# Modulation sums moved from VectorE to TensorE for the first blocks, and the order of the first splits

**Trace summary.** One profiled execution on the slowest core, in us unless ns is written; L12 is line 12 of the kernel. 1 busy time (PEld: TensorE's weight loads), 2 busy tenths in 40 slices (PEclk: granted clock), 3 DMA queues, 4 the chain that ended last, 5 costly groups with the idle time before them and its releaser, 6 DMA issues.

```text
span 1323.7 us, 15694 instructions
## 1 busy us (share of the span) xinstructions
PE 1294.2 (98%) x5745; PEld 1067.3 (81%) x5745; DVE 943.4 (71%) x1126; ACT 633.5 (48%) x880; POOL 308.1 (23%) x182
## 2 busy tenths in 40 slices
PE   6999999999999999999999999999999999999997
PEld 4877788888887888888888878887888888888886
DVE  6889887878878787685678796768667556335555
ACT  6465556564646464523365554244244233223654
POOL 0034443634524332030300022131232130000000
PEclk8999999999999999999899999999999999999998
DMA  9912142323232341597748212222222222853563
GB/s 308 318 48 78 54 132 63 101 84 111 68 112 76 104 132 49 197 358 241 232 156 255 72 32 64 96 64 64 96 64 64 96 64 87 310 191 111 162 222 126
DMA packets 152864, 174.15 MB, mean 132 GB/s; under 512 B 7180, under 2 KB 115924, under 8 KB 152788
## 3 DMA queue, kind: packets, MB, share of 16 engines
q1 hardware_dynamic: 152788, 173.15, 41.2%
HBM read 143.76 MB, written 29.36 MB: 131 GB/s over the span
## 4 chain that ended last, share of the span: by engine, by line
PE 88%; DVE 9%; issue 1%; ACT 1%; DMA 1%; SPq 0%; DVEq 0%; ACTq 0%
PE psum L2102 29%; PE psum L2104 28%; PE psum L2103 28%; DVE X L1458 1%; PE psum L2228 1%; DVE w_lo L1368 1%; DMA whole_x<-in_x 1%; PE psum L2426 1%; DVE X L1464 1%; DVE w_lo L1391 0%; DVE w_lo L1383 0%; DVE macc L1483 0%; DVE win L1935 0%; DVE d_lo L1953 0%; DVE bufs L1602 0%
## 5 line engine op out<-in xcount | busy, mean ns | idle before, releaser
L2102 PE MATMUL psum<-X,w_hi 128*128 128x512 f32 x1396 | 548.0, 393 | 7.3 <-DVE bufs L1420 2.1
L2104 PE MATMUL psum<-X,w_lo 128*128 128x512 f32 x1396 | 544.7, 390 | 0.0
L2103 PE MATMUL psum<-X,w_hi 128*128 128x512 f32 x1396 | 544.4, 390 | 0.0
L2102 PEld LDWEIGHTS psum<-X,w_hi 128*128 128x128 f32 x1396 | 262.8, 188 | 65.8 <-issue 7.6
L2104 PEld LDWEIGHTS psum<-X,w_lo 128*128 128x128 f32 x1396 | 262.7, 188 | 55.5
L2103 PEld LDWEIGHTS psum<-X,w_hi 128*128 128x128 f32 x1396 | 262.9, 188 | 54.3 <-issue 0.5
L1368 DVE TENSOR_TENSOR w_lo<-raw,w_hi 128x1024 fp32r<-128x1024 f32 (+2 forms) x98 | 104.5, 1068 | 134.5 <-ACT w_hi L857 134.2
L857 ACT ACTIVATE w_hi<-raw 128x1024 fp32r<-128x1024 f32 (+2 forms) x98 | 89.7, 916 | 190.9 <-PE psum L2104 163.6
L880 ACT ACTIVATE w_hi<-ssum 128x512 fp32r<-128x512 f32 x140 | 87.1, 626 | 112.5 <-PE psum L2104 81.1
L814 POOL TENSOR_TENSOR ssum<-ssum,raw 128x512 f32<-128x512 f32 x35 | 58.1, 1659 | 330.9 <-DVE w_lo L1391 330.9
L1391 DVE TENSOR_TENSOR w_lo<-ssum,w_hi 128x512 fp32r<-128x512 f32 x140 | 117.2, 843 | 24.5 <-ACT w_hi L880 23.8
(11 more groups left out here) (242 smaller groups left out, 1839.8 us busy)
## 6 DMA issues: line engine op xcount, KB each, us to landing
raw<-in_hy_w_in SPq DMA_DIRECT2D x48, 512.0 KB, 5.1
raw<-in_pool_w_in SPq DMA_DIRECT2D x32, 512.0 KB, 5.4
bufs<-y_dram SPq DMA_DIRECT2D x48, 256.0 KB, 4.0
whole_x<-y_dram SPq DMA_DIRECT2D x48, 256.0 KB, 3.5
aux<-in_mod_w SPq DMA_DIRECT2D x16, 512.0 KB, 3.9
y_dram<-bufs SPq DMA_DIRECT2D x16, 512.0 KB, 2.7
raw<-in_hy_w_out SPq DMA_DIRECT2D x16, 512.0 KB, 5.1
raw<-in_mod_w SPq DMA_DIRECT2D x16, 512.0 KB, 5.4
```

The source lines that it names most:

```text
L2102: nc.tensor.matmul(out_, whi, xhi, start=first, stop=False, skip_group_check=check)
L2103: nc.tensor.matmul(out_, whi, xlo, start=False, stop=False, skip_group_check=check)
L2104: return nc.tensor.matmul(out_, wlo, xhi, start=False, stop=last, skip_group_check=check)
```

**Starting point.**

| what | value |
|---|---|
| median of 3 runs | 1323.42 us (1321.74 to 1324.26) |
| the profiled execution's own time | 1325.57 us |
| its span | 1323.7 us |
| TensorE (PE) busy | 1294.2 us, 98% of the span |
| VectorE (DVE) busy | 943.4 us, 71% |
| ScalarE (ACT) busy | 633.5 us, 48% |
| PE busy, first slice of 33.1 us / the next | 6 tenths / 9 tenths or more |
| DMA rate in the first two slices of 33.1 us | 308 and 318 GB/s |

**Task.**

```python
c_act = jax.nn.silu(c)
for layer in range(DEPTH):                                # 2 layers
    mod = c_act @ mod_w[layer] + mod_b[layer]             # (1024) @ (1024 x 3072)
    shift, scale, gate = jnp.split(mod, 3, axis=-1)
    h = rmsnorm(x, norm_g[layer]) * (1.0 + scale[:, None, :]) + shift[:, None, :]
    if layer % 2 == 0:
        y = even_mixer(h, ...)                            # begins with h @ w_in, (1024 x 1024) @ (1024 x 6144)
    else:
        y = odd_mixer(h, ...)
    x = x + gate[:, None, :] * y
return rmsnorm(x, final_g)
```

**Change tried.** Block 0 and block 1 of the modulation are summed on TensorE alone (16 products with one moving column each), block 2 half on TensorE (8) and half on VectorE (4 operations), blocks 3 to 7 with one row group on TensorE and seven on VectorE, as before. Block 0's products stand between the transposes of `x`. The PSUM banks of the transposes and sums are dealt anew. The loads of block 1's weights now stand before the third projection's weights. On VectorE the low part of `h`'s block 0 comes right after two weight splits, and the third split after block 1's shift and scale. The five products without use are gone.

```diff
-DIRECT = KB - 1
+ADDED = (0, 0, 4, 7, 7, 7, 7, 7)
...
-        J["x", b] = ps.job(2 * ((1 + b) % 4), 2 * ((1 + b) % 4) + 1)
-    J["vec"] = ps.job(2, 3)
+        slot = (1, 2, 3, 0, 1, 2, 0, 1)[b]
+        J["x", b] = ps.job(2 * slot, 2 * slot + 1)
+    J["vec"] = ps.job(4, 5)
     for k in range(KB):
-        J["ms", k] = ps.job(6)
+        J["ms", k] = ps.job(6 + k % 2)
...
-            for unit in LOADS[:3]:
-                ring_load(unit)
+            ring_load(LOADS[0])
+            ring_load(LOADS[1])
             stage_load(1)
+            ring_load(LOADS[2])
             stage_load(2)
...
-            def accumulate(k, rows=range(DIRECT)):
+            def accumulate(k):
                 at, ring = k % 3, k % 2
                 dve.wait_ge(stage_in[at], 64 * (k // 3 + 1))
-                for kk in rows:
+                for kk in range(ADDED[k]):
...
-                if b >= 5:
-                    accumulate(0, range(2 * b - 10, 2 * b - 8))
             place_rows(SB - 2)
-            accumulate(0, range(6, DIRECT))
...
             shift_scale(0)
-            for unit in LOADS[:3]:
-                split_lo(unit)
-            for k in range(KB):
-                if k:
-                    shift_scale(k)
+            split_lo(LOADS[0])
+            split_lo(LOADS[1])
+            low_h(0)
+            shift_scale(1)
+            split_lo(LOADS[2])
+            accumulate(2)
+            low_h(1)
+            for k in range(2, KB):
+                shift_scale(k)
                 if k < KB - 1:
                     accumulate(k + 1)
                 low_h(k)
...
+            def mod_sums(k, rows=None):
+
+                total, direct = area(("ms", k)), range(ADDED[k], KB)
+                for kk in direct if rows is None else rows:
+                    if kk == direct[0]:
+                        take(J["ms", k])
+                        pe.wait_ge(stage_in[k % 3], 64 * (k // 3 + 1))
+                    for part in range(2):
+                        ins = nc.tensor.matmul(total[:, part:part + 1], stage(k % 3, kk)[:, part * P:(part + 1) * P],
+                                               ca[:, kk:kk + 1], start=(kk, part) == (direct[0], 0), stop=ADDED[k] == 0 and kk == KB - 1,
+                                               skip_group_check=True)
+                if ADDED[k]:
+                    pe.wait_ge(macc_step, sum(ADDED[:k + 1]))
+                    for part in range(2):
+                        ins = nc.tensor.matmul(total[:, part:part + 1], macc[:, k % 2, part * P:(part + 1) * P],
+                                               ones[:, 0:1], start=False, stop=True, skip_group_check=True)
+                if rows is None or rows[-1] == KB - 1:
+                    ins.then_inc(psum_full, 1)
...
+                if b in (3, 4):
+                    if b == 3:
+                        pe.wait_ge(small, 1)
+                    mod_sums(0, range(4 * b - 12, 4 * b - 8))
...
-            mod_sums(0)
-
-            for b in range(SB - 4, SB):
-                pe.wait_ge(evacuated[J["x", b].slot], J["x", b].done)
-            for n in range(5):
-                nc.tensor.matmul(psum[:, 7, :], ones[:, :], xT[:, n, 0:HALF], start=True, stop=True,
-                                 skip_group_check=True)
             for k in range(KB):
                 if k < KB - 1:
                     mod_sums(k + 1)
                 pe.wait_ge(h_ready, k + 1)
```

More of the change, by code:

```diff
@@ L130, in build @@
             BANKS["O", 1, p, n] = (n,)
-    FULL_ORDER = ["c"] + [("x", b) for b in range(SB)] + ["vec"] + [("ms", k) for k in range(KB)]
+    FULL_ORDER = ["c"] + [("x", b) for b in range(5)] + [("ms", 0)] + [("x", b) for b in range(5, SB)] + ["vec"]
+    FULL_ORDER += [("ms", k) for k in range(1, KB)]
     FULL_ORDER += [(name, 0) for name in HEAD0]
@@ L2281, in _ @@
                 pe.wait_ge(h_ready, k + 1)
-                for name, slot, last in ((("xa", 0), 0, ("x", 7)), (("gc", 0), 1, "vec"), (("v", 0), 2, ("x", 5))):
+                for name, slot, last in ((("xa", 0), 0, ("x", 6)), (("gc", 0), 1, ("x", 7)), (("v", 0), 2, "vec")):
                     if k == 0:
```

**Effect.** Slower: a run takes 0.55% more time than it did.

The kernel after the change took 1330.62 us (median of 5, 1328.97 to 1332.72) against 1323.42 us (median of 5) for the one before: a ratio of 1.0055, 95% interval 1.0041 to 1.0070. It is slower.

The account below looks back on a forecast made before the run. TensorE was taken to bound the kernel from h's first product on, VectorE before it. A 3.6 us earlier start less 1.0 us for block 2's products gave about 2.6 to 3 us: 1320.6 us, range 1317.8 to 1323.8.

Parts of the forecast that it names:

- a gain of 3.6 us: Before h's first product: VectorE's low part of h's block 0 ends at about 31 us, 3.6 us sooner.
- the strongest way to a slower kernel: Block 0's products at the lower clock hold up the transposes, first block runs slowly: 1325 us; slower by over 0.2%: 0.10.
- late staged weights: Part of the slower case: with them, the slow first block costs the gain and some, 1325 us.
- The forecast's prices for block 1's 16 products: TensorE before h: 2.7 us at 0.34 us for two, or 4.8 us at 0.60, ending near 30 to 31 us.
- block 2's products cost about 1 us: Behind h's start on TensorE: 8 direct products in place of 2, about 1.0 us more.
- the third weights: Before h: they land behind another 1 MB of loads, at about 26 us; ScalarE still splits them before forming h.
- the idle products: First block: half a block of products at the lower clock remains as before; without five idle products it could run slowly.

**Why the prediction was wrong.**

It forecast 1320.6 us; the kernel took 1330.62 us, outside the range and on the other side.

**The main cause.** TensorE works in order, and the sums of the modulation were put in front of work that others wait for. Two delays make the loss. First, block 0's 16 one-column products stand among the transposes of `x` and need a PSUM bank that still held `x`'s block 2; VectorE emptied it only after scaling block 4. TensorE stood still for 3.62 us, ran the products for 3.54 + 3.21 us, and ended the transposes at 30.5 in place of 24.2 us, so h's first product came at 36.98 in place of 34.78 us. The kernel before stood still there as well, for 2.92 us, until `x`'s block 4 was scaled; with the bank emptied earlier the first eight products run inside that time (13.25 to 15.17 us) and hold up nothing. Second, block 2's sums between h's blocks 0 and 1 take 2.13 in place of 0.79 us. Emptying the bank earlier brought the ratio to the kernel before from 1.0055 to 1.0020; making only block 2's sums as before brought it to 1.0028; with both the kernel took 0.9990 of the time before. The rest of the change could stay, and the loss was gone.

**The step that failed.** The forecast followed VectorE alone: it took a weight split and the accumulations out of VectorE's chain and had the low part of h's first block end at about 31 us, a gain of 3.6 us. It gave block 0's products no term in the sum, though they stand in TensorE's order ahead of the last transposes; measured, h's first product came 2.20 us later in place of 3.6 us sooner. The bank they need was never looked at: the change deals the banks anew, and the bank's last user is `x`'s block 2. The forecast did name the hold-up of the transposes as the strongest way to a slower kernel, 1325 us, but gave slower a chance of 0.10. What it also named there, late staged weights, did not set the time: the later blocks of h follow each other every 5.0 to 5.2 us, as before, and where the bank is emptied early TensorE waits 1.32 us for block 1's staged weights but ends block 1's sums at 32.1 us, ahead of the low part of h (32.7 us).

**A term mis-sized: one-column products at the lower clock.** The forecast's prices for block 1's 16 products were 2.7 us, or 4.8 us from a row of 0.60 us for two, read where the granted clock was 0.66, between the two levels. At the lower clock through and through 16 records, eight products, took 3.41 us, so 16 take 6.8 us; at the full clock eight took 1.84 us, so 16 take 3.7 us. The price had to be read together with the granted clock of the stretch: in rows of 5 us between 15 and 30 us it was 0.55 to 0.76 in the kernel before and 0.50 to 0.61 after. In the kernel after this did not set h's start: block 1's 16 products took 4.80 us and ended at 35.55 us, ahead of the low part of h.

**Right: block 2's products cost about 1 us.** They cost 1.34 us in the trace (2.13 less 0.79), and block 7's first product came 1.16 us sooner without them. By the timed runs it was more, 1.0055 to 1.0028, with intervals that just touch.

**Right, but hidden, and 2 us too early: the third weights.** The forecast had h's start wait for the weights of the third projection, loaded later than before, until about 26 us. In the kernel after this is hidden behind the transposes. With the bank emptied early and block 2's sums as before, ScalarE did wait 1.5 us for that load, until 28.2 us, and h began at 32.84 us. So even without the two delays the gain at the start is 1.94 us, not 3.6. What the old order of the loads would give there was not run.

**Half wrong: the idle products.** The change drops five products without use of their result, and the forecast had the share of h's products at the lower clock remain as it was. In the kernel as changed that is nearly so (its block 0 took 5.6 us of products against 5.8 us before, both from the first to the start of block 2's sums). But by themselves the idle products are worth something: the kernel before, with these alone left out, took 1.0018 times as long. And where h starts early, its products meet the lower clock: with the bank emptied early, h started 2.05 us before the kernel before, but block 7 started 1.80 us after it, and block 2's larger sums are 1.34 us of these 3.85 us (2.05 + 1.80). Of the 1.94 us that both edits win at the start, 1.16 us go back between blocks 0 and 1.

**What stays open.** The profiled executions of the kernels before and after differ by 4.4 us in span: 3.3 us are there at block 7's first product, and 1.1 us come at about 113 us, where two operations of VectorE took 2.38 in place of 1.29 us. The pair took 2.38 us in the kernels of all six experiments, too, also in the kernel before without its idle products, so the change is not shown to be its cause. In the one execution where it took 1.29 us, an addition of GpSimd beside it took 4.02 us in place of 1.67 us.

The medians of the timed runs differ by more, 7.2 us (5.4 to 9.3 us by the interval). Of that, 2.15 us are there because the profiled execution of the kernel before, 1325.57 us, was slower than all five of its timed runs (1321.74 to 1324.69 us). The timed runs also list a granted clock each, a mean over the run: 0.982 to 0.985 in the five of the kernel after, 0.987 to 0.993 in the 50 of the kernel before. Where in the runs without a trace the clock is lower, nothing shows.

One place far behind the change differs between traces. From 640 to 650 and 650 to 660 us the granted clock is 0.68 and 0.81 in the kernel before and 0.88 and 0.61 after, which, worked out from these rows, is the same 10.2 us at the lower clock in both, so their 4.4 us are not from there. It is 0.83 and 1.00 in the kernel with both edits, and 0.93 and 0.90 in the kernel before without its idle products, 3.4 us at the lower clock. The span of the latter's execution is 0.2 us below that of the kernel before, although its block 7 starts 1.70 us later. So the kernels are compared here by the starts of h's blocks and by many timed runs, not by the spans of single executions.

The Trainium skill, in "TensorE: Matmul & The Clock Gate", section "Wait — 56ns, not 53.3ns?", says that products of 512 columns follow each other every 427 ns at 1.2 GHz and about 216 ns at 2.4 GHz. The trace agrees at the lower level, with 0.43 us where the granted clock is 0.50; at the upper level it has 0.23 us where the clock is 1.00, a little more than the page.

**What to carry to other kernels.**

Work moved to an engine "with idle time" enters that engine's order: look up which buffer or bank each moved instruction needs, who empties it and when, and what stands behind it in the queue, before counting the idle time as free. When a stage starts sooner, read the clock of the stretch that it will now run in; part of an early start can be given back there. And when a change with several parts loses, undo them one at a time and together: here two small edits turned a loss of 0.55% into a time 0.1% below the kernel before (interval 0.01 to 0.20%).

**What the hardware showed that was not expected.**

- TensorE's records and weight loads filled 20 to 30 us in the changed kernel without a gap (5.00 of 5.00 us in 20 to 25 and in 25 to 30 us), with one-column products and transposes, and the granted clock was 0.50 and 0.52, the lower of the two levels. A TensorE that is busy by the profile need not be at 2.4 GHz.
- A one-column product of the modulation shows as two records, of 0.115 us each at the full clock (1.84 us for 16) and 0.213 us at the lower (3.41 us for 16). So it takes 0.23 and 0.43 us, as long as one of h's products of 512 columns, which is one record. The idle products of 512 columns show as two records like the one-column ones and took 0.46 us a record at the full clock (2.74 us for six): a 512th of the columns costs a quarter of the time. The Trainium skill's page "TensorE: Matmul & The Clock Gate", section "LDWEIGHTS (loading the stationary operand)", says that a weight load's time goes with the columns of the weights; every one of these products loads 128 columns anew, which would fit, but no run here changed that number.
- With three idle products of 512 columns put in at 13.9 to 16.6 us, the granted clock was 1.00 from 15 to 20 us, where it was 0.61 without them, and in the same execution h's products 20 us later ran more of their time at the lower clock than without them (13 against six of block 0 behind its first, and eight against none of block 1).
- The stretch at the lower clock does not lie at the same place in every execution. In the kernel before, with and without its idle products, TensorE's order is the same up to 26 us; yet in 15 to 20 and 20 to 25 us the granted clock was 0.55 and 0.76 in one execution and 0.71 and 0.50 in the other, and the last eight transposes of `x` took 1.07 and 1.94 us.
